# Two adaLN vectors of layer 1 take other places in the weight stream of layer 0

## The diff under test

Four units of SH_F of layer 1, which stood ahead of FG1, FU1, FG2 and FU2 of layer 0, stand one ahead of each of PC0, PC1, OUT0 and OUT1. Four units of GT_F of layer 1 move from ahead of FG3, FU3, FG4 and FU4 to the places that became free. The sum of SH_F of layer 1 moves from behind FG3 to behind FG0. The units and the work on them stay the same; the host lays the units out in the new order.

```diff
@@ -68,8 +68,8 @@
         (0, (0, GT_M), ("A0", "A0", "G1", "G1")), (0, (0, SH_F), ("A1", "A1", "V0", "V0")),
         (0, (0, SC_F), ("V1", "V1", "P0", "P0")), (0, (1, SH_M), ("P1", "P1", "U0", "U0")),
         (0, (1, SC_M), ("U1", "T00", "T01", "T10")), (0, (1, SC_F), ("PA0", "PA1", "POOL", "T11")),
-        (0, (0, GT_F), ("FG0",) * 4), (0, (1, SH_F), ("FG1", "FU1", "FG2", "FU2")),
-        (0, (1, GT_F), ("FG3", "FU3", "FG4", "FU4")), (1, (1, GT_M), ("G0",) * 4)):
+        (0, (0, GT_F), ("FG0",) * 4), (0, (1, SH_F), ("PC0", "PC1", "OUT0", "OUT1")),
+        (0, (1, GT_F), ("FG1", "FU1", "FG2", "FU2")), (1, (1, GT_M), ("G0",) * 4)):
     for _q, _b in enumerate(_blocks):
         ADA_BEFORE.setdefault((_l, _b), []).append((*_vector, _q))
 
@@ -79,7 +79,7 @@
 ADA_AFTER = {(_l, _b): [] for _l in range(DEPTH) for _b in BLOCKS}
 for _l, _vector, _blocks in (
         (0, (0, GT_M), ("A1", "V0")), (0, (0, SH_F), ("P0",)), (0, (0, SC_F), ("P1",)), (0, (1, SH_M), ("U1",)),
-        (0, (1, SC_M), ("PA0",)), (0, (1, SC_F), ("T20",)), (0, (0, GT_F), ("FU0", "FG1")), (0, (1, SH_F), ("FG3",)),
+        (0, (1, SC_M), ("PA0",)), (0, (1, SC_F), ("T20",)), (0, (0, GT_F), ("FU0", "FG1")), (0, (1, SH_F), ("FG0",)),
         (1, (1, GT_M), ("A0", "G1")), (1, (1, GT_F), ("V0", "V1"))):
     for _q, _b in enumerate(_blocks):
         ADA_AFTER[_l, _b].append((*_vector, _q))
```

## What the kernel has to compute

```python
for l in range(DEPTH):                               # DEPTH 2, D 1024, SEQ 512, D_FF 2816
    ada = (c_act @ w_ada[l] + b_ada[l])[:, None, :]  # w_ada[l]: 1024 x 6144
    sh_m, sc_m, gt_m, sh_f, sc_f, gt_f = jnp.split(ada, 6, axis=-1)
    h = rmsnorm(x, g_mix[l]) * (1.0 + sc_m) + sh_m
    z = h @ w_in[l] + b_in[l]                        # u, v, p, a, a_gate, gates
...
    y_a = spatial_gating(u, v, ...) @ w_pa[l]
    y_b = multiscale_pool(p, ...) @ w_pb[l]
    y_c = conformer_conv(a, a_gate, ...) @ w_pc[l]
    merged = gates[:, :, 0] * y_a + gates[:, :, 1] * y_b + gates[:, :, 2] * y_c
    x = x + gt_m * (merged @ w_out[l])
    h = rmsnorm(x, g_ffn[l]) * (1.0 + sc_f) + sh_f
    g_part, u_part = jnp.split(h @ w_ffn_in[l], 2, axis=-1)
    x = x + gt_f * ((jax.nn.silu(g_part) * u_part) @ w_ffn_out[l])
return rmsnorm(x, g_final)
```

## The kernel as it stood

| | |
|---|---|
| time, median of 3 | 697.57 us (695.23 to 713.45) |
| profiled execution: time, span | 698.93 us, 696.4 us (slowest of 8 cores; the others from 687.5) |
| PE busy | 611.4 us (88%) |
| DVE busy | 470.1 us (68%) |
| ACT busy | 310.5 us (45%) |
| HBM read | 225.82 MB, 325 GB/s over the span |
| hardware DMA queue | 96.4% of 16 engines' span |
| chain that ended last | PE 51%, DVE 25%, DMA 15%, ACT 4%, issue 3% |

### Its profile

One profiled execution on the slowest core, in us unless ns is written; L12 is line 12 of the kernel. 1 busy time (PEld: TensorE's weight loads), 2 busy tenths in 40 slices (PEclk: granted clock), 3 DMA queues, 4 the chain that ended last, 5 costly groups with the idle time before them and its releaser, 6 DMA issues.

```text
span 696.4 us, 8244 instructions; the slowest of 8 cores (687.5 to 696.4 us)
## 1 busy us (share of the span) xinstructions
PE 611.4 (88%) x3052; PEld 390.8 (56%) x3052; DVE 470.1 (68%) x955; ACT 310.5 (45%) x416; POOL 0.2 (0%) x4
## 2 busy tenths in 40 slices
PE   2659999989999788779999999599996999699974
PEld 0247777766676576557777877488733342233321
DVE  5254698999989969697656686779999823521201
ACT  1134543643363859536646582477422243132210
POOL 0000000000000000000000000000000000000000
PEclk9859999999999999998888888589997888688887
DMA  8999999999999998699999999999999899999994
GB/s 256 341 318 350 339 345 341 341 335 337 340 341 343 338 333 292 225 318 336 342 321 351 325 346 341 348 343 321 323 334 348 301 336 342 343 344 325 350 339 129
DMA packets 31995, 226.61 MB, mean 325 GB/s; under 512 B 3608, under 2 KB 3736, under 8 KB 4948
## 3 DMA queue, kind: packets, MB, share of 16 engines
q1 hardware_dynamic: 31956, 226.10, 96.4%
HBM read 225.82 MB, written 0.26 MB: 325 GB/s over the span
## 4 chain that ended last, share of the span: by engine, by line
PE 51%; DVE 25%; DMA 15%; ACT 4%; issue 3%; SPq 1%; DVEq 0%; ACTq 0%
DMA raw<-weights_in 15%; PE psum L1296 13%; DVE wlo L847 9%; PE psum L1306 8%; DVE conv L975 8%; PE psum L1307 7%; PE psum L1308 7%; PE psum L1372 3%; PE psum L1286 2%; PE psum L1298 2%; ACT whi L574 1%; PE psum L1426 1%; PE psum L1302 1%; PE psum L1303 1%; PE psum L1495 1%
## 5 line engine op out<-in xcount | busy, mean ns | idle before, releaser
L847 DVE TENSOR_TENSOR wlo<-raw,whi 128x1024 fp32r<-128x1024 f32 x184 | 218.5, 1218 | 47.5 <-ACT whi L574 47.0
L574 ACT CAST whi<-raw 128x1024 fp32r<-128x1024 f32 x184 | 185.5, 1050 | 135.9 <-DMA raw<-weights_in 114.1
L1306 PE MATMUL psum<-whi,h 128*128 128x512 f32 x256 | 113.6, 444 | 15.9 <-DVE wlo L847 13.5
L975 DVE SCALAR_TENSOR_TENSOR conv<-zc,col,conv 128x128 f32<-128x128 f32 (+1 forms) x480 | 115.5, 310 | 0.3
L1307 PE MATMUL psum<-whi,h 128*128 128x512 f32 x256 | 107.5, 420 | 0.0
L1308 PE MATMUL psum<-wlo,h 128*128 128x512 f32 x256 | 107.3, 419 | 0.0
L1372 PE MATMUL psum<-raw,cact 128*32 128x256 f32 x768 | 56.8, 434 | 22.0 <-DMA raw<-weights_in 13.1
L1306 PEld LDWEIGHTS psum<-whi,h 128*128 128x128 f32 x256 | 53.1, 207 | 37.3 <-issue 21.7
L1307 PEld LDWEIGHTS psum<-whi,h 128*128 128x128 f32 x256 | 53.3, 208 | 12.4 <-issue 2.2
L1308 PEld LDWEIGHTS psum<-wlo,h 128*128 128x128 f32 x256 | 53.2, 208 | 11.7
L584 ACT COPY half<-psum 64x512 f32<-64x512 f32 x37 | 21.3, 576 | 65.3 <-PE psum L1296 63.0
(11 more groups left out here) (222 smaller groups left out, 711.4 us busy)
## 6 DMA issues: line engine op xcount, KB each, us to landing
raw<-weights_in SPq DMA_DIRECT2D x211, 1024.0 KB, 16.9
ws_t<-ws_in SPq DMA_DIRECT2D x2, 512.0 KB, 22.0
raw<-weights_in SPq DMA_DIRECT2D x2, 512.0 KB, 26.1
fix<-fixed_in SPq DMA_DIRECT2D x1, 704.0 KB, 29.7
x_w<-x_in SPq DMA_DIRECT2D x1, 512.0 KB, 12.0
col<-cols_in SPq DMA_DIRECT2D x1, 336.0 KB, 13.0
x_e<-x_in SPq DMA_DIRECT2D x1, 256.0 KB, 13.0
ws_t<-ws_in SPq DMA_DIRECT2D x1, 256.0 KB, 32.0
```

The lines of the kernel that those rows point to most:

```text
L574: nc.scalar.copy(hi_slot(s), raw_slot(s)).then_inc(*hi_done.up(s))
L847: V.tensor_tensor(lo_slot(s), raw_slot(s), hi_slot(s).bitcast(f32), ALU.subtract).then_inc(*lo_done.up(s))
L975: i = V.scalar_tensor_tensor(out=a, in0=zs, scalar=w, in1=a, op0=ALU.mult, op1=ALU.add)
L1306: pe.matmul(to, hi, w_hi, start=start, stop=False)
```

## On the chip

The edit hardly moved the run time (-0.44%).

| | before | after |
|---|---|---|
| time, median of 19 runs each | 697.82 us | 696.62 us |
| lowest | 694.99 us | 689.96 us |
| ratio after to before | | 0.9956 (95% interval 0.9938 to 0.9975) |

The kernel is 0.44% faster, about 3.1 us of 697.8. The ratio leaves disturbed runs out, the medians don't; the profiled execution of after was disturbed on cores 2 and 3 from about 120 us on, far ahead of the change, so the two traces are compared on core 6, whose mean clock was 0.875 before and 0.876 after. Its span fell from 694.8 to 689.3 us.

The account below looks back on a forecast made before the run. Transfers were taken as the limit except in a 7.0 us full-ring pause and layer 0's TensorE-bound feed-forward part. Of the time won back, at most 2.1 + 2.5 = 4.6 us passes, 3.5 taken: 697.6 - 3.5 = 694 us, range 689 to 699.

Parts of the forecast that it names:

- The moved units win back most of the 7.0 us pause: PC0 to OUT1, 270 to 300 us: up to four more transfers start, winning back most of 7.0 us.
- TensorE saves 5.0 us in the feed-forward part: Layer 0 feed-forward part, bounded by TensorE: four units of 1.26 us each leave it, 5.0 us.
- 2 to 3 us of the same work are hidden in the earlier stretch: PC0 to OUT1: 2 to 3 us of the moved units' work falls into TensorE's idle time, mostly OUT0's wait.
- Layer 1 starts 2 to 3 us earlier: Start of layer 1: 2 to 3 us earlier, from the TensorE work hidden in the earlier stretch.
- A lead of at most 4.6 us gets past layer 1's first blocks: Layer 1, 475 to 500 us: at most 2.1 + 2.5 = 4.6 us passes; the rest becomes a pause.
- 3.5 us reach the end: Behind 500 us transfers set the pace, so what passes reaches the end; 3.5 us taken.
- The 2.1 us of slack: Layer 1, 475 to 500 us: shortest issue to landing 6.9 us against 4.8, so only about 2.1 us still queued.
- The time is what one core loses or gains: Whole kernel, assumed without being stated: the 3.5 us gain was taken straight off the time of 697.6 us.
- The other side, about 700 us: PC0 to OUT1 lengthens by 5 us, nothing hidden, FU0's low parts some 2 us late; no separate chance given.

Follow-up runs that it names:

- the second measurement: The changed kernel run again with no edit, on one chip beside new runs of the kernel before: ratio 0.9925 (0.9899 to 0.9951).

## Review

### Why the time came out inside the range, and which steps missed

The main cause of the 0.44%: the stream of weights is the limit for most of the kernel, and it had paused for 7.0 us from 270 to 300 us behind a full ring. Four 1 MB units that TensorE uses up in about 1 us each now stand in that stretch. The transfers run through it (DMA share 1.00 for 0.60 from 280 to 290 us on core 6), 2.29 MB or 6.7 us more are moved by 300 us, and the typical core ends 5 to 6 us earlier. What turns this into time is the second half of the same move: the feed-forward part has 5 us less TensorE work, so that cores at a clock of 0.81 there keep over half of the lead (cores 6 and 7 kept 1.86 of 2.72 and 1.31 of 2.40 MB at 500 us). With the order of the transfers alone changed, and the 5 us still in the feed-forward part, the typical core gained 5.5 us but the kernel took 0.9991 of the time before (0.9955 to 1.0026). With the same transfers and the feed-forward part relieved it took 0.9916 (on another chip, as the next). With the full change and 5 us of products put back into the feed-forward part it took 1.0016, none of the gain. So the transfers need the relief. TensorE's work alone moved, with the transfers in the old order, took 0.9964, for 0.9925 of the full change beside it: it brings about half by itself, with 0.74 MB more moved by 300 us at a clock that stays at 1.00.

Point by point:

- *The moved units win back most of the 7.0 us pause.* Right: 6.7 us.
- *TensorE saves 5.0 us in the feed-forward part, and 2 to 3 us of the same work are hidden in the earlier stretch.* The saving was right. Hidden was more than all of it, not half: on core 6 OUT1 ended 2.5 us earlier, not 2 to 3 us later. The missed cause is the clock. Before, OUT0 started behind 3.3 us of idle time and ran at 0.50 from 284 to 288 us; with a unit inside the wait it ran at 1.00.
- *Layer 1 starts 2 to 3 us earlier.* Core 6 ended the feed-forward part 3.6 us earlier, at the same clock of 0.81 in it; near the forecast, but from two misses that cancel, since waits of 1.8 us ahead of the gap's adaLN units (none before) and 4.4 us ahead of the norm's transposes (0.3 before) were not foreseen. The queue that fills the pause also delays FG0's first units, and ScalarE and VectorE, in program order, wait for them ahead of OUT1's residual.
- *A lead of at most 4.6 us gets past layer 1's first blocks, 3.5 us reach the end.* This step missed as a statement on the cores. The 2.1 us of slack (6.9 - 4.8 us, the shortest times from issue to landing late and in the pause) were read from a single core, the slowest; on core 6 before the late one was 10.2 us. On cores 4 and 5, at a clock of 0.97 in the feed-forward part (0.81 before), nothing was lost between 300 and 500 us (leads over the kernel before of 1.83 and 2.20 MB became 2.29 and 2.48). On cores 6 and 7, at 0.81 both times, part was lost (2.72 and 2.40 MB became 1.86 and 1.31). The spans of these four cores fell by 5.6, 3.7, 5.5 and 3.3 us. The typical core over the compared runs gained 6.2 us in the second measurement. In the first it ended at 687.4 us; the core spans of the kernel before are not known there, but 692.7 us from the second would make it 5.3 us. So 3.5 us was too small for a core.
- *The time is what one core loses or gains.* This was the silent step. The time is that of the slowest of 8 cores, and which pair of cores runs the feed-forward part at 0.81 changes from run to run. Cores with a mean clock below 0.895 gained 2.6 us in the second measurement (692.8 to 690.2 us in the mean), the others 4.7 us (690.6 to 685.9 us). That the forecast of 3.5 us met the measured 3.1 us is in part luck: a gain per core that was set too low stood against the smaller gain of the slowest core, which was left out. The second measurement, on one chip, gave 0.9925 (0.9899 to 0.9951), 5.2 us; where between the two the change lies on other chips is open.
- *The other side, about 700 us.* It didn't come: the four units lengthened nothing, and the sum of SH_F behind FG0 added no wait that shows (on core 6 the next adaLN unit moved from 323.7 to 326.2 us, no more than the 2.65 us of the transposes ahead of it).

Still open is why a pair of cores gets 0.81 or 0.97 in the feed-forward part, and whether the change acts on it. In the profiled executions it was about 0.81 on 6 of 8 cores before, on 2 of 8 after, on none in the second execution of the changed kernel, and on 4 of 8 with TensorE's work alone moved. One execution each is few, but the mean clocks of all compared runs point the same way on the chip of the second measurement: below 0.895 were 96 of 128 cores of the kernel before, 6 of 40 with the change, 16 of 80 with the transfers alone and 23 of 80 with TensorE's work alone. The gains at like clock, 2.6 and 4.7 us, are both below the 6.2 us of the typical core, so on that chip part of its gain is that more cores had the higher clock. On the other chip it can't be the cause: there only 10 of 136 cores of the kernel before were below 0.895, 5 of 48 in the variant that took 0.9916, and the typical core still gained 5.9 us.

### What to carry to other kernels

When a prefetch ring is full because the compute behind it stalls, place there the stream units that are cheapest to use up: here each was used up in about 1 us and let a transfer into the pause. Then look at the later stretch in which the compute engine is the limit, on a core at its lower clock: here the lead survived on such cores only when work left that stretch in the same move. And for a time set by the slowest of several cores, read the slack from every core and at either clock, not from one.

### What the runs showed of the hardware

- In all eight traces the mean granted clock from 310 to 430 us was either 0.79 to 0.82 or 0.94 to 0.99, on the same side for the two cores of a pair (0 and 1, 2 and 3, and so on), and it differed between pairs of one die: in the trace after, cores 4 and 5 had 0.97 and cores 6 and 7 had 0.81. The Trainium skill ("TensorE: Matmul & The Clock Gate", Part 1, Seeing it yourself) tells of a limiter that takes a whole die to 13/16, or 81.2%, once three of its cores run dense products. The value agrees with the rows' 0.81; that a whole die goes together does not hold in these traces.
- With the 5 us of small products in it, the feed-forward part is slower than the stream at 0.81 and keeps up at 1.00: with the same instructions and the same stream, the DMA share from 420 to 440 us was 0.77 on core 0 and 1.00 on core 4 of one execution.
- With 1.07 us of small products inside a wait of 3.3 us, TensorE ran the following block at 1.00 where it had run at 0.50. From 280 to 290 us the clock was 1.00 on all 8 cores of the second execution of the changed kernel, and 0.66 to 0.91 with the same transfers but one product for eight in each of the four units. With such products ahead of four blocks, and the feed-forward part relieved of as many, the kernel took 0.9964 of its time with no unit of the stream moved; how much of that the clock alone brings was not separated.
